# The projections of a hybrid attention layer: three stages merged into one, with the norm's factor applied behind the products

## The edit

One stage `projections` takes the place of the three. Every engine walks one list of steps, each doing what is its own in a step. x is multiplied by the norm's weight alone before it is split; the factor of a token, from the sum of squares, is computed beside the products (`ss`) and applied as the products are evicted: by ScalarE per row for the value rows, by VectorE per column for the blocks. The value and gate columns come in two halves, one while x is loaded, the other after block 2. The first key block is multiplied while x comes in. The other blocks follow in a mixed order; x is buffered three chunks deep, weights in two buffers. GpSimd no longer subtracts weights; VectorE does. The constants are loaded in the attention stage.

```diff
-def norm_and_rows(nc, name, src, w_dram, w_rows_dram, const_dram, xh, xl, consts, dst, stored):
...
-def project(nc, name, w_dram, plan, xh, xl, stored):
...
-def project_gdn(nc, name, w_dram, par_dram, xh, xl, kv_dst, q_dst, tail_dram, tail_stored):
...
+def projection_blocks():
+    k = [(SB_LONG, n) for n in range(SBW // P)]
+    q = [(SB_SHORT, n) for n in range(4, 8)]
+    z = [(SB_SILU, n) for n in range(8, 16)]
+    gq, gk, gv = ([(GDN_LONG if part else GDN_SHORT, 3 * h + part) for h in range(GH)] for part in range(3))
+    return [k[0], k[1], q[0], q[1], gk[0], gq[0], gv[0], q[2], k[2], q[3], gk[1], gq[1], gv[1], z[0], k[3], z[1], z[2],
+            gk[2], gq[2], gv[2], z[3], gk[3], gq[3], gv[3], z[4], z[5], z[6], z[7]]
+def projections(nc, name, i, o, tmp):
     H = GDN_TAPS - 1
     NPAR = H + GDN_TAPS
...
+    NX, NRAW, NRING, NB = 3, 6, 3, 6
+    NG = SEQ // P + 1
...
+    STEPS = []
+    add = lambda *step: STEPS.append(step)
+    for n in range(2):
+        add("load", n)
+    for j in range(NX):
+        add("xload", j)
+    add("square", 0)
+    add("scale", 0)
+    for c in range(2):
+        add("rsplit", 0, c)
+    k0 = 0
+    for j in range(NG):
+        if 0 < j and j + 1 < NG:
+            add("square", j + 1)
+            add("scale", j + 1)
+        add("round", j)
+        add("low", j)
+        if j + NX < NG:
+            add("xload", j + NX)
+        if j == 0:
+            for c in range(2, NRAW):
+                add("rsplit", 0, c)
+            for c in range(NRAW, KC):
+                add("rload", 0, c)
+            for c in range(NRAW, KC):
+                add("rsplit", 0, c)
+            add("square", 1)
+            add("scale", 1)
+        if j in (1, 2):
+            add("split", j - 1)
+        if j == 3:
+            add("load", 2)
+        add("mul", ("rows", 0, j))
+        add("ss", j)
+        add("evac", ("rows", 0, j))
+        while k0 < len(CTX) and CTX[k0].stop <= xcols[j].stop:
+            add("mul", ("blk", 0, k0))
+            add("evac", ("blk", 0, k0))
+            k0 += 1
+    for c in range(NRAW):
+        add("rload", 1, c)
+    pending = []
+    for n in range(1, NBLK):
+        if n == 3:
+            for j in range(NG):
+                add("mul", ("rows", 1, j))
+                add("evac", ("rows", 1, j))
+        for g in range(len(groups[n])):
+            add("mul", ("blk", n, g))
+            if g == 0 and n + 1 < NBLK:
+                add("split", n + 1)
+                add("load", n + 2)
+            done = []
+            if is_long[n] and g == 2:
+                for m in pending:
+                    add("sums", m)
+                pending, done = [], pending
+            add("evac", ("blk", n, g))
+            for m in done:
+                add("norm", m)
+            if n == 1 and g == 1:
+                for c in range(NRAW):
+                    add("rsplit", 1, c)
+                for c in range(NRAW, KC):
+                    add("rload", 1, c)
+            if n == 1 and g == 2:
+                for c in range(NRAW, KC):
+                    add("rsplit", 1, c)
+        if n in gdn:
+            add("silu", n)
+            if n in normed:
+                pending.append(n)
+    assert not pending
...
+                if step == "xload":
+                    j = a[0]
+                    if j >= NX:
+                        sp.wait_ge(lowered, j - NX + 1)
+                    sp.dma_start(x_raw[:, j % NX, :, 0:xcols[j].stop - xcols[j].start], by_chunk(i["x"])[:, :, xcols[j]]
+                                 ).then_inc(x_in[j % NX], 16)
+                elif step == "load":
+                    n = a[0]
+                    if n >= 2:
+                        sp.wait_ge(w_ready, 2 * (n - 1))
+                    if n:
+                        sp.dma_start(w_raw[:, n % 2], src(n)).then_inc(w_in[n % 2], 16)
+                    if n == 2:
+                        sp.dma_start(par[:], i["par_gdn"]).then_inc(par_in, 16)
...
         @block.gpsimd
         def _(pool):
+            for step, *a in STEPS:
+                if step == "square":
+                    j = a[0]
+                    w = xcols[j].stop - xcols[j].start
+                    to = slice(P - w, P)
+                    pool.wait_ge(squared, j + 1)
+                    pool.tensor_tensor(sq_x[:, 0:4, 0:w], sq_x[:, 0:4, 0:w], sq_x[:, 4:8, 0:w], ALU.add)
+                    pool.drain()
+                    pool.tensor_tensor(sq_x[:, 0:2, 0:w], sq_x[:, 0:2, 0:w], sq_x[:, 2:4, 0:w], ALU.add)
+                    pool.drain()
+                    if j >= 2:
+                        pool.wait_ge(summed, j - 1)
+                    pool.tensor_tensor(sqs[:, j % 2, to], sq_x[:, 0, 0:w], sq_x[:, 1, 0:w], ALU.add).then_inc(reduced, 1)
         @block.tensor
         def _(pe):
+            pe.wait_ge(const_set, 3)
+            for step, *a in STEPS:
+                if step == "mul":
+                    it = a[0]
+                    k = number[it]
                     if k >= NB:
+                        pe.wait_ge(*copied(items[k - NB]))
+                    if it[0] == "rows":
+                        _, h, j = it
+                        out = bank(it)[:, 0:HV]
+                        if h == 0:
+                            pe.wait_ge(lowered, j + 1)
+                        for c in range(KC):
+                            if j == 0:
+                                pe.wait_ge(r_split, h * KC + c + 1)
+                            pe.matmul(out, xh[:, c, toks[j]], r_hi[:, c], start=(c == 0), stop=False)
+                            pe.matmul(out, xl[:, c, toks[j]], r_hi[:, c], start=False, stop=False)
+                            mm = pe.matmul(out, xh[:, c, toks[j]], r_lo[:, c], start=False, stop=(c == KC - 1))
+                    else:
+                        _, n, g = it
+                        cols = groups[n][g]
+                        b = n % 2
+                        out = bank(it)[:, 0:cols.stop - cols.start]
+                        if n == 0:
+                            pe.wait_ge(lowered, chunks_for(cols))
+                        for c in range(KC):
+                            if g == 0 and c % (KC // 2) == 0:
+                                pe.wait_ge(w_ready, 2 * n + c // (KC // 2) + 1)
+                            pe.matmul(out, w_hi[:, b, c], xh[:, c, cols], start=(c == 0), stop=False)
+                            pe.matmul(out, w_hi[:, b, c], xl[:, c, cols], start=False, stop=False)
+                            mm = pe.matmul(out, w_lo[:, b, c], xh[:, c, cols], start=False, stop=(c == KC - 1))
+                    mm.then_inc(product, 1)
+                elif step == "ss":
+                    j = a[0]
+                    w = xcols[j].stop - xcols[j].start
+                    pe.wait_ge(reduced, j + 1)
+                    if j >= 2:
+                        pe.wait_ge(rooted, 2 * (j - 1))
+                    pe.matmul(ss[:, j % 2, 0:w], mean[:], sqs[:, j % 2, P - w:], start=True, stop=True, skip_group_check=True)
+                    pe.matmul(ss[:, j % 2, w:w + 1], sqs[:, j % 2], mean[:, 0:1], start=False, stop=True, skip_group_check=True
+                              ).then_inc(summed, 1)
+                elif step == "sums":
+                    n = a[0]
+                    pe.wait_ge(y_squared, squares_order.index(n) + 1)
+                    for m, g in enumerate(sum_groups[n]):
+                        k = sums_before[n] + m
+                        if k >= 2:
+                            pe.wait_ge(y_logs, k - 1)
+                        pe.matmul(ss[:, k % 2, 0:g.stop - g.start], ones[:], sq_of(n)[:, g], start=True, stop=True
+                                  ).then_inc(y_summed, 1)
         @block.scalar
         def _(act):
+            act.dma_start(w_raw[:, 0], src(0)).then_inc(w_in[0], 16)
+            for c in range(NRAW):
+                act.dma_start(r_raw[:, c], i["w_rows"][:, c, 0:HV]).then_inc(r_in[c], 16)
+            nc.scalar.preload_act_table_set("natural_log_exp_and_others")
+            act.wait_ge(const_set, 3)
+            for step, *a in STEPS:
+                if step == "square":
+                    j = a[0]
+                    w = xcols[j].stop - xcols[j].start
+                    act.wait_ge(x_in[j % NX], j // NX * 16 + 16)
+                    if j:
+                        act.wait_ge(reduced, j)
+                    nc.scalar.activation(sq_x[:, :, 0:w], x_raw[:, j % NX, :, 0:w], ACT.Square).then_inc(squared, 1)
+                elif step == "round":
+                    j = a[0]
+                    w = xcols[j].stop - xcols[j].start
+                    act.wait_ge(scaled, j + 1)
+                    nc.scalar.copy(xh[:, :, xcols[j]], x_raw[:, j % NX, :, 0:w]).then_inc(rounded, 1)
+                elif step == "ss":
+                    j = a[0]
+                    w = xcols[j].stop - xcols[j].start
+                    act.wait_ge(summed, j + 1)
+                    if j:
```

(201 more changed lines are left out.)

283 lines of the change are left out of this document (107 added, 176 removed).

## What the kernel has to compute

```python
def run_trunk(...):
    h = x
    for layer in range(DEPTH):
        xn = rms_norm(h, norm_w[layer])
        ...
            out, k_rows, v_rows, s_i, buf_i = ab_mixer(xn, ab_w_in[i], ...)
...
def ab_mixer(xn, w_in, sb_bias, conv_w, ...):
    proj = jnp.einsum('ntd,dc->ntc', xn, w_in)
    sb_q, sb_k, sb_v, sb_z, g_qkv, g_z, g_b, g_a = jnp.split(proj, splits, axis=-1)
    ...
    o_a = stick_breaking_attention(q, keys, vals, sb_bias, q_offset).reshape(n, t, SB_WIDTH) * jax.nn.silu(sb_z)
    qkv, new_buf = causal_conv(g_qkv, gdn_buf, conv_w)
    qkv = jax.nn.silu(qkv)
    gq, gk, gv = jnp.split(qkv, [GDN_QK_WIDTH, 2 * GDN_QK_WIDTH], axis=-1)
    gq = l2norm(gq...) * (GDN_DK ** -0.5)
    gk = l2norm(gk...)
```

## Where the time went without the edit

| what | us |
|---|---|
| kernel before, median of 3 runs (lowest 1304.18, highest 1350.17) | 1310.38 |
| span of the profiled execution, slowest core | 1311.4 |
| PE busy in that span | 1076.6 (82%) |
| DVE, ACT, POOL busy | 658.3, 539.5, 222.2 |
| granted clock of that core, mean | 0.916 |
| Ln of 128x128 on ACT (L200), one | 0.364 |
| Exp of 128x128 on ACT (L202), one | 0.311 |
| eviction of 128x260 on ACT (L177), one | 0.377 |
| sums matmul of 128x128 on PE (L222), one | 0.332 |

### One profiled run, no edit

How to read it: one execution, slowest core, us unless ns; L and a number is a source line. 1 busy time by engine, 2 the same in 40 slices (tenths; PEclk the granted TensorE clock), 3 DMA queues, 4 the chain that set the end, 5 groups by cost and what they waited for, 6 DMA issues and landing times. The chain is left out here.

```text
span 1311.4 us, 19361 instructions; the slowest of 8 cores (1275.5 to 1311.4 us)
## 1 busy us (share of the span) xinstructions
PE 1076.6 (82%) x7300; PEld 941.8 (72%) x7300; DVE 658.3 (50%) x1498; ACT 539.5 (41%) x1040; POOL 222.2 (17%) x245
## 2 busy tenths in 40 slices
PE   0999699859999997599999095874998987389996
PEld 0999699859898996366666083644776776389996
DVE  3874110214545554589888444552433433356673
ACT  4452110232544455377767152332443433244443
POOL 3441000002111110000000503336542110000000
PEclk9999899989999999699999598867889898699999
DMA  6451212441122010711300548684556530735550
GB/s 151 116 132 65 73 60 86 130 132 48 43 95 97 21 65 5 203 43 41 77 1 4 158 85 235 223 230 144 173 170 215 152 92 9 233 134 162 178 161 34
DMA packets 135558, 146.84 MB, mean 112 GB/s; under 512 B 49738, under 2 KB 110234, under 8 KB 133930
## 3 DMA queue, kind: packets, MB, share of 16 engines
q1 hardware_dynamic: 119274, 93.46, 25.9%
q0 software_dynamic: 11520, 40.93, 9.5%
q10 hardware_dynamic: 4672, 11.22, 2.4%
HBM read 120.49 MB, written 25.09 MB: 111 GB/s over the span
## 5 line engine op out<-in xcount | busy, mean ns | idle before, releaser
L273 PE MATMUL projg_acc<-xh,projg_w_hi 128*128 128x412 f32 (+2 forms) x352 | 123.9, 352 | 11.1 <-POOL projg_w_lo L307 11.1
L274 PE MATMUL projg_acc<-xl,projg_w_hi 128*128 128x412 f32 (+2 forms) x352 | 121.9, 346 | 0.0
L275 PE MATMUL projg_acc<-xh,projg_w_lo 128*128 128x412 f32 (+2 forms) x352 | 121.8, 346 | 0.0
L273 PE MATMUL proj_acc<-xh,proj_w_hi 128*128 128x412 f32 (+2 forms) x256 | 85.4, 334 | 17.1 <-DVE proj_w_lo L307 17.1
L307 POOL TENSOR_TENSOR projg_w_lo<-projg_w_raw,projg_w_hi 128x1024 fp32r<-128x1024 f32 x12 | 37.9, 3159 | 331.8 <-ACT projg_w_hi L303 331.8
L766 PEld LDWEIGHTS pattn_out<-pattn_v,pattn_a 128*128 128x128 f32 x528 | 69.2, 191 | 31.9 <-issue 27.7
L1297 POOL DMA_INDIRECT gdn_kvp<-in_pool,gdn_index x64 | 61.7, 963 | 144.1 <-PE gdn_pout L1413 128.3
L274 PE MATMUL proj_acc<-xl,proj_w_hi 128*128 128x412 f32 (+2 forms) x256 | 85.2, 333 | 0.0
L275 PE MATMUL proj_acc<-xh,proj_w_lo 128*128 128x412 f32 (+2 forms) x256 | 85.1, 333 | 0.0
L237 PE MATMUL rows_acc<-rows_hi,xh 128*128 128x260 f32 x272 | 78.9, 290 | 0.4 <-DVE rows_lo L250 0.4
L273 PE MATMUL finish_acc<-finish_xn_hi,finish_w_hi 128*128 128x272 f32 x256 | 74.4, 291 | 4.9 <-DVE finish_xn_lo L2006 4.9
(11 more groups left out here) (316 smaller groups left out, 2694.4 us busy)
## 6 DMA issues: line engine op xcount, KB each, us to landing
finish_w_raw<-in_w_finish SPq DMA_DIRECT2D x48, 512.0 KB, 4.0
tmp_gdn_kv<-projg_y ACTq DMA_DIRECT2D x8, 1028.0 KB, 5.2
proj_w_raw<-in_w_proj SPq DMA_DIRECT2D x16, 512.0 KB, 6.5
gdn_kv<-tmp_gdn_kv SPq DMA_DIRECT2D x16, 512.0 KB, 5.4
rows_x<-in_x SPq DMA_DIRECT2D x15, 512.0 KB, 4.6
projg_w_raw<-in_w_gdn SPq DMA_DIRECT2D x12, 512.0 KB, 4.0
out_vb<-rows_out SPq DMA_DIRECT2D x16, 260.0 KB, 4.7
out_k<-proj_out SPq DMA_DIRECT2D x4, 1028.0 KB, 5.4
```

Source lines behind the costliest of these rows:

```text
L273: pe.matmul(out, w_hi(c), x_hi(c), start=(c == 0), stop=False)
L274: pe.matmul(out, w_hi(c), x_lo(c), start=False, stop=False)
L275: mm = pe.matmul(out, w_lo(c), x_hi(c), start=False, stop=(c == KC - 1))
```

## Expected

Up to the attention TensorE was taken as the bound; 175 loop + 364 products + 24 weights + 12 clock gives 575 us against 516, with the shorter tail some 50 us more: 1360 us, range 1310 to 1405.

## Timing with the edit

Run time went up by 9.9%.

The changed kernel took 1434.71 us (median of 4 runs, 1427.95 to 1440.16), the kernel before, run beside it, 1311.18. The ratio is 1.099, with a 95% interval of 1.092 to 1.105: slower by 124 us. Some executions of these kernels (one of the kernel before here, none of the changed one) are slow, with one die at a lower granted clock (1350.17 us in place of some 1310); the ratios and intervals here are taken without them.

The account below looks back on a forecast made before the run.

Parts of the forecast that it names:

- The factor ahead of the next rounding makes a serial loop: While x comes in, ScalarE's factor of chunk j precedes rounding of j+1 and waits for sums behind TensorE's row products.
- 8.4 us per chunk, 11 with a key group, loop end near 175 us: Loop of 17 chunks, each 8.4 us, 11 with a key group; from a start near 20 us it ends near 175.
- The clock: 12 us more: TensorE, idle half of the loop, may get a lower clock there: another 12 us, an estimate.
- products that I had counted at 364 us: Products left after the loop, with only 66 of the 430 us done by its end: 364 us.
- Weights behind the SiLU: eight places of 3 us, 24 us: Value-block weights behind a short query block are rounded only after the key block's SiLU: 3 us at eight such places, 24.
- Products of 430 us at full clock in all three stages: Before the attention, the three stages need some 430 us of TensorE, counted from row-product times; the rest is idle.
- Evictions that cost no more with a factor: Evictions of projection products that apply the norm's factor; the forecast's sum charged nothing extra for the multiplication.
- The shorter tail, some 8 us: The projection stage ends with a short block before the attention, some 8 us less tail.
- The other side: a loop of 7 us, hidden weights, about 1285 us: Strongest opposing case: loop at 7 us, weight waits vanish in queues, clock holds, about 1285 us; faster was given 0.08.

## Review

### Why the time went up by 124 us, and where the prediction stood

The main cause is the order of steps while x comes in, a loop in which hardly anything overlaps. On ScalarE the norm's factor of chunk j stood ahead of the rounding of chunk j+1, and the factor waits for sums that TensorE issues behind the row products of chunk j. TensorE then rests until the next rounding and the low part behind it are done, and is granted half its clock for a part or all of the next products. With the rounding and the low part of the next chunk put ahead of the factor, together with the square and the scaling of the chunk after it, the kernel took 1353.5 us in place of 1434.7, and the last factor of the loop, its end, started at 125.6 us in place of 209.6. The second cause is the place of the SiLU: moved behind the rounding of the next weights, alone, it gave 1405.5 us. Both moves together gave 1319.0 us, 1.010 of the kernel before. Those are 116 of the 124 us.

The prediction said 1360 us, in 1310 to 1405, slower by 50. The direction was right, the size was not: the measured loss was two and a half times the forecast and outside the range. What failed is the pricing of the two stretches: the length of a pass of the loop, and the wait at each late set of weights. Its steps, one by one:

- *The factor ahead of the next rounding makes a serial loop.* Right as a mechanism. The dependency was read from the order of steps in the diff, and the kernel with the order changed shows it.
- *8.4 us per chunk, 11 with a key group, loop end near 175 us.* This term was mis-sized, and it is the first half of the failure. The mean period measured 11.3 us, and the loop ended near 210. The prediction took each operation at the duration it had in the kernel before. There TensorE was never at rest in this stretch: row products cost 0.118 us. In the loop it rests before each chunk, some 6 us and behind a key group 3. In a pass of 12.2 us that was followed closely, the granted clock was 0.50, the 24 products took 5.3 us rather than 2.8, and the low part 2.29 us rather than 1.21. Over the loop, the kernel with products that nothing reads in TensorE's idle time, and so a clock of 1.00 in the bursts looked at, ended it 23 us earlier. The low part took 1.89 us on average, 0.68 more than it was priced at, which makes 11 us in 16 chunks, an estimate from these means. Together these make 34 of the 35 us between 175 and 210.
- *The clock: 12 us more, an estimate for which no row was given.* Too small: the 23 us in the loop are already twice that. In the second stretch, from the loop's end to the last projection product, TensorE was busy for 386 us at a granted clock of 0.93, for products that I had counted at 364 us by their spacing at full clock, so about 20 us more. With both orders moved the same stretch had 378 us at 0.97, so the clock is a part of these 20 us and not shown to be all of them.
- *Weights behind the SiLU: eight places of 3 us, 24 us.* This term was mis-sized too, and it is the second half of the failure. The eight places were there, at 6.1 to 6.5 us each, and two smaller ones came on top: the waits for low parts of weights came to 55.4 us. The prediction charged the SiLU, a table load and the square against a queue that runs ahead. But ScalarE stood at that SiLU until VectorE had convolved the last group (22.3 us the first time, with the table load of 1.28 us long over), so the queue had no lead. With the SiLU moved they fell to 30.0 us, and where it was looked at, the rest waits for VectorE's convolution.
- *Products of 430 us at full clock in all three stages.* Near what the kernel before shows: up to its last projection product TensorE was busy for 446 us at a granted clock of 0.97. In the changed kernel the same work took 496 us at 0.88.
- *Evictions that cost no more with a factor*, which the sum left at nothing. It held: 586 ns for an eviction of 412 columns times the factor, 587 for the copy before.
- *The shorter tail, some 8 us.* It held, and was larger: from the last projection product to the first score of the attention it took 27.5 us before (511 to 538.5) and 15 us after (651.5 to 666.3).
- *The other side: a loop of 7 us, hidden weights, about 1285 us.* With the orders changed the loop ran at 5.8 us per chunk, yet the kernel came to 1319 us, not below the kernel before, with 25.5 us of waits for weights left. Taking all of these waits off would give some 1293 us, an estimate; no run reached it.

In us at TensorE's last projection product: predicted 175 for the loop and 364 + 24 + 12 behind it, 575 in all, against 516 for the kernel before; measured 210 and 442, 651, against 511.

The Trainium skill, "SBUF — State Buffer", section "Who interferes with whom", says that a VectorE instruction with two inputs in SBUF contends with a GpSimd instruction that reads SBUF. The trace agrees in its durations, 2.29 us with a GpSimd addition beside it and 1.22 us without; that the port is the reason was not tested by itself.

What stays open is why the kernel with both orders moved is still 1.0% (0.6 to 1.5%) slower than the three stages. Its last projection product ends near 531 us against 511. Up to there TensorE was idle for 66 us in both, so the 20 us are not in its waits: it was busy for 465 us at a granted clock of 0.95, against 446 us at 0.97. How much of that is the clock and how much the added sums, no run separated. A shorter tail, 14 us against 27.5, gives most of it back.

### What to carry to other kernels

When several engines walk one list of steps, look for a step that waits for another engine and stands ahead of work that engine will need next: here the factor, which nothing urgent needed, held the rounding that everything needed, for 81 us. Price such a loop with the durations of the state it makes, not with those of the old profile: here TensorE rested 3 to 6 us between bursts and ran them in part or whole at half clock, for 23 us, and two engines that had been apart in time ran side by side and held each other up. Put steps that only finish a result behind the steps that feed the next product.

### What the runs showed of the hardware that was not expected

In the changed kernel a rest of 6.0 us ahead of a chunk's row products (those from 127.38 us), and one of 3.0 us (those from 141.26 us), were followed by a granted clock of 0.50 for the whole burst. It is not so after each rest: after another of 3.0 us the products from 177.10 us first started 0.12 us apart, as at full clock, and from 178.07 us on 0.22 us apart, as at half. With filling products two rests looked at were 0.7 and 1.1 us, and the clock stayed at 1.00. Adding 560 products that nothing reads made the kernel 20 us faster.

VectorE and GpSimd held each other up in turn, one instruction at a time. In the pass shown above, VectorE's scaling of 128x1024 began at 123.80 us, 0.04 us ahead of GpSimd's addition of 128x512. The scaling took 1.23 us, its usual time, and the addition 2.30 us in place of 1.30. VectorE's subtraction began at 124.94 us, while that addition ran, and took 2.29 us in place of 1.22. In the kernel with the loop's order changed there is a pair that began the other way round, GpSimd first:

```profile
94.08 1.29 POOL L432 TENSOR_TENSOR proj_sq_x<-proj_sq_x 128x512 f32<-128x512 f32 x1 [1.23 <-ACT proj_sq_x L510]
```

```profile
94.19 2.27 DVE L593 TENSOR_TENSOR proj_x_raw<-proj_x_raw,proj_norm_w 128x1024 f32<-128x1024 f32 x1
```

Here the addition kept its 1.29 us and the scaling took 2.27. In these pairs the one that began first kept its time, and the other ran 1.0 to 1.1 us longer, a little less than the first still had to run.
